# Differential attention on one core: scores of the first two tiles in one visit, v's product later, new order of three engines

### Which function is being tuned?

```
def one_block(args):
    qi, blk = args
    q_pos = blk * Q_BLOCK + jnp.arange(Q_BLOCK, dtype=jnp.int32)
    s = jnp.einsum('bqhcd,bkhcd->bhcqk', qi, k).astype(f32) * scale
    bias = rel_bias_table.astype(f32)[t5_bucket(key_pos[None, :] - q_pos[:, None])]
    s = s + bias.transpose(2, 0, 1)[None, :, None]
    mask = key_chunk[None, :] <= chunk_id(q_pos)[:, None]
    p = jax.nn.softmax(jnp.where(mask, s, -jnp.inf), axis=-1)
    wts = p[:, :, 0] - lam * p[:, :, 1]
    return jnp.einsum('bhqk,bkhe->bqhe', wts.astype(v.dtype), v)
...
o = rmsnorm(o, subln_g, SUBLN_EPS) * (1.0 - lam_init)
return o.reshape(B_, L, D_MODEL) @ w_o
```

### What was edited?

**TensorE.** `first_scores` makes tile 0 and tile 1 (and in a head with a group the meta tile) one after the other, into different columns of banks 4 and 5 (0, 144 and 416 on). The product with v follows two projection pieces later (after `fill(1, 0, 2)`) and waits until all of these were read. `o_sums` and tile 2's scores stand together. Steps 8 and 9 have their own lists: step 8 begins with the transposes of tile 3's weights, not with five blocks of the output product. `LATE_BANKS` ends in banks 2 and 0, so that no product waits for a bank, and the FFN's first part now waits for all eight sums in `h`.

**VectorE.** One `row_maxima` after the other for tiles 0 and 1; then `weights_lo("w3")`. At the end of a step `weights_lo("w2")` and the low parts of q and k come ahead of reading v. `combine(2)` comes before `weights_lo("w01")`. The split of k's weight tile (`t0 + 5`) moves from the end of a step to the start of the next, as `t0 + 1`. After attention, `y_lo` of columns 2 to 7 comes after all eight `add_late`.

**ScalarE.** `weights_hi("w2")` ahead of the high parts of q and k; the copies of the meta columns early in the next step, behind `weights_hi("w3")`; exponentials of tiles 0 and 1 together.

No operation is taken away or added, apart from one small memset on VectorE less at each of the two meta tiles. The diff comes in the order of the file: constants and numbering, TensorE, ScalarE, VectorE. Changes of form and VectorE's list of step 9 are cut.

```diff
 EARLY_BANKS = (0, 2, 0, 0, 2, 0, 2, 0)
-LATE_BANKS = (4, 6, 2, 0, 4, 6, 4, 6)
+LATE_BANKS = (4, 6, 2, 0, 4, 6, 2, 0)
+PAIR_AT = (0, META + P)
+META_AT = 2 * META + 3 * P
...
+    if isinstance(h, int):
+        order = (0, 1, QT, 2, 3) if h in GROUPS else (0, 1, 2, 3)
+        return h * QT + sum(g < h for g in GROUPS) + order.index(j)
...
-                        pe.wait_ge(s.h_ready, NB * hn + 4)
+                        pe.wait_ge(s.h_ready, NB * hn + (NB if r == R_FFN1 else 4))
...
+                if j > 1:
+                    pe.wait_ge(s.scores_read, tile_number(h, j))
+                elif j == 0:
+                    wait(pe, s.scores_read, tile_number(h - 1, QT - 1) + 1)
...
-                    col = part * HALF
+                    col = PAIR_AT[j] if j < 2 else part * HALF
...
+                score(h, par, 0)
+                score(h, par, 1)
+                if group_of(h):
+                    score_meta(h)
...
                     pe.wait_ge(s.qk_ready, h1 * 2 + 2)
-                    score(h1, par, 0)
-                fill(0, 4, 8, 5)
+                    first_scores(h1, par)
...
+                fill(1, 0, 2)
                 if old:
-                    if mid:
-                        pe.wait_ge(s.scores_read, tile_number(h1, 0) + 1)
+                    pe.wait_ge(s.scores_read, tile_number(h1, QT if group_of(h1) else 1) + 1)
                     pe.wait_ge(s.turned_lo, turn_number(h, "w3") + 1)
                     weights_times_v(h2)
...
-                fill(1, 0, 2, 2)
+                fill(1, 2, 6)
+                if old:
+                    banks67_free(h, "sums")
+                    o_sums(h2)
                 if mid:
                     if old:
                         pe.wait_ge(s.o_copied, h2 + 1)
-                    score(h1, par, 1)
-                fill(1, 2, 4, 2)
-                if old:
-                    banks67_free(h, "sums")
-                    o_sums(h2)
-                fill(1, 4, 6, 2)
-                if mid:
                     score(h1, par, 2)
-                fill(1, 6, 8, 2)
...
-                if mid and group_of(h1):
-                    score_meta(h1)
...
+                h, h1, h2 = HEADS, HEADS - 1, HEADS - 2
+                turn_last_weights(h2)
+                some_early(5)
+                pe.wait_ge(s.qk_ready, h1 * 2 + 2)
+                first_scores(h1, 0)
+                some_early(3)
+                pe.wait_ge(s.scores_read, tile_number(h1, QT) + 1)
+                pe.wait_ge(s.turned_lo, turn_number(h, "w3") + 1)
+                weights_times_v(h2)
+                pe.wait_ge(s.qkv_read, h1 * 3 + 3)
+                banks67_free(h, "v")
+                turn_v(h1)
+                some_early(4)
+                banks67_free(h, "sums")
+                o_sums(h2)
+                some_early(2)
+                pe.wait_ge(s.o_copied, h2 + 1)
+                score(h1, 0, 2)
+                some_early(4)
+                banks67_free(h, "w01")
+                turn_weights(h1, (0, 1)).then_inc(s.turned, 1)
+                pe.wait_ge(s.part_added, 2)
+                score(h1, 0, 3)
+                some_early(2)
+                banks67_free(h, "o")
+                spread_factors(h2)
+                some_early(4)
+                banks67_free(h, "w2")
+                turn_weights(h1, (2,)).then_inc(s.turned, 1)
+                some_early(3)
...
+                if mid:
+                    act.wait_ge(s.qk_ready, h1 * 2 + 2)
+                    act.activation(m.qkm_hi[:, :, ds(h1 * META, META)], m.qk_hi[:, :, 0:META], ACT.Copy)
+                    act.activation(m.qkm_lo[:, :, ds(h1 * META, META)], m.qk_lo[:, :, 0:META], ACT.Copy)\
+                       .then_inc(s.qk_meta_copied, 1)
+                    act.wait_ge(s.qkv_read, h1 * 3 + 3)
+                    act.activation(m.v_meta[:, ds(h1 * META, META)], m.v[:, 0:META], ACT.Copy).then_inc(s.v_meta_copied, 1)
...
                     exponentials(h1, 0)
+                    exponentials(h1, 1)
+                    if group_of(h1):
+                        exponentials(h1, QT)
...
+                if mid:
+                    weights_hi(h, "w2", 2, 2)
...
-                if mid:
-                    weights_hi(h, "w2", 2, 2)
...
+                dve.wait_ge(s.scores_done, tile_number(h, j if j > 1 else QT if group_of(h) else 1) + 1)
...
+                if mid:
+                    split_lo(t0 + 1, h, 4, SLOT)
+                    row_maxima(h1, par, 0)
+                    row_maxima(h1, par, 1)
+                    if group_of(h1):
+                        meta_maxima(h1)
+                if old:
+                    weights_lo(h, "w3", 3, 3, h2 if group_of(h2) else None)
                 if not (isinstance(h, int) and h <= 2):
                     o_lo(h - 3)
-                if old:
-                    weights_lo(h, "w3", 3, 3, h2 if group_of(h2) else None)
-                if mid:
-                    row_maxima(h1, par, 0)
-                if proj:
-                    split_lo(t0 + 2, h, 4, 512)
-                elif mid:
-                    split_lo(first["attn_out"] + 2, 0, 0, EARLY * P)
+                split_lo(t0 + 2, h, 4, 512)
                 if mid:
                     combine(h1, 0)
-                if proj:
...
+                    combine(h1, 1)
+                    if group_of(h1):
+                        combine(h1, QT)
...
+                read_projection(h, par, 0, m.q, HEAD_DIM ** -0.5)
...
-                    row_maxima(h1, par, 1)
...
+                    v_lo(h, h1)
+                split_lo(t0 + 3, h, 4, 512)
...
-                    combine(h1, 1)
                     row_maxima(h1, par, 2)
...
+                    dve.wait_ge(s.turned, turn_number(h, "w01") + 1)
+                    combine(h1, 2)
                     weights_lo(h, "w01", 0, 1)
-                    combine(h1, 2)
                     row_maxima(h1, par, 3)
...
-                if mid and group_of(h1):
-                    row_maxima(h1, par, QT)
-                if proj:
-                    read_projection(h, par, 2, m.v, 1.0)
-                    for c, x in enumerate((m.q, m.k)):
-                        dve.wait_ge(s.qk_hi_ready, h * 2 + (c + 1))
-                        dve.tensor_tensor(m.qk_lo[:, c, :], x[:, :], m.qk_hi[:, c, :].bitcast(F32), ALU.subtract)\
-                           .then_inc(s.qk_ready, 1)
+                if old and group_of(h2):
+                    om_lo(h2)
                 if mid:
                     weights_lo(h, "w2", 2, 2)
-                if mid and group_of(h1):
...
+                for c, x in enumerate((m.q, m.k)):
+                    dve.wait_ge(s.qk_hi_ready, h * 2 + (c + 1))
+                    dve.tensor_tensor(m.qk_lo[:, c, :], x[:, :], m.qk_hi[:, c, :].bitcast(F32), ALU.subtract)\
+                       .then_inc(s.qk_ready, 1)
+                read_projection(h, par, 2, m.v, 1.0)
...
+                h, h1, h2 = HEADS, HEADS - 1, HEADS - 2
+                out0 = first["attn_out"]
+                o_lo(h - 3)
+                split_lo(out0 + 1, 0, 0, EARLY * P)
+                row_maxima(h1, 0, 0)
+                row_maxima(h1, 0, 1)
+                meta_maxima(h1)
+                weights_lo(h, "w3", 3, 3)
+                combine(h1, 0)
+                add_early(0)
+                split_lo(out0 + 2, 0, 0, EARLY * P)
+                combine(h1, 1)
+                combine(h1, QT)
+                v_lo(h, h1)
+                add_early(1)
+                guess_factors(h2, h)
+                row_maxima(h1, 0, 2)
+                split_lo(out0 + 3, 0, 0, EARLY * P)
+                dve.wait_ge(s.turned, turn_number(h, "w01") + 1)
+                combine(h1, 2)
+                weights_lo(h, "w01", 0, 1)
+                add_early(2)
+                row_maxima(h1, 0, 3)
+                norm_rows(h2, h)
+                split_lo(out0 + 4, 0, 0, EARLY * P)
+                combine(h1, 3)
+                weights_lo(h, "w2", 2, 2)
+                add_early(3)
+                split_lo(out0 + 5, 0, 0, EARLY * P)
...
+                if d in (1, 4):
+                    y_lo(d // 3, Y_FFN1, ROW_FFN + 1, 0, TOK)
+                if d in (3, 6):
+                    split_lo(first["up1"] + d // 3 - 1, 0, 0, SLOT)
+            for d in range(2, NB):
+                y_lo(d, Y_FFN1, ROW_FFN + 1, 0, TOK)
```

213 lines of the change are left out of this document (98 added, 115 removed).

### Where does the old version spend its time?

How to read it: one execution, slowest core, us unless ns; L and a number is a source line. 1 busy time by engine, 2 the same in 40 slices (tenths; PEclk the granted TensorE clock), 3 DMA queues, 4 the chain that set the end, 5 groups by cost and what they waited for, 6 DMA issues and landing times.

```text
span 2056.4 us, 40288 instructions
## 1 busy us (share of the span) xinstructions
PE 2007.3 (98%) x15908; PEld 1944.4 (95%) x15908; DVE 1569.8 (76%) x2223; ACT 896.7 (44%) x1415; POOL 224.7 (11%) x337
## 2 busy tenths in 40 slices
PE   7999999999998999999999999999999999999998
PEld 7999999989887899999999999999999988999997
DVE  6797778767775779777968896687888757977794
ACT  6443334345554534333438764333343334433342
POOL 5000000422212200000051111000000151000000
PEclk8999999999998999999999999999999989999999
DMA  5423333332111223333336541223342422233332
GB/s 164 135 83 103 93 111 89 97 105 62 54 52 44 78 83 103 98 86 102 98 108 139 130 107 52 83 83 103 102 122 66 126 67 82 83 102 102 102 103 93
DMA packets 304528, 195.22 MB, mean 95 GB/s; under 512 B 7354, under 2 KB 297147, under 8 KB 304148
## 3 DMA queue, kind: packets, MB, share of 16 engines
q1 hardware_dynamic: 298972, 175.08, 29.8%
q0 software_dynamic: 4240, 14.09, 3.2%
q10 hardware_dynamic: 1192, 4.34, 0.5%
HBM read 179.45 MB, written 6.44 MB: 90 GB/s over the span
## 4 chain that ended last, share of the span: by engine, by line
PE 81%; DVE 9%; ACT 4%; issue 3%; DVEq 1%; POOLq 1%; DMA 0%; SPq 0%; ACTq 0%; POOL 0%
PE ps L924 38%; PE ps L1188 34%; PE ps L1041 2%; PE ps L1299 2%; PE ps L982 1%; DVE scores L2558 1%; ACT scores L1896 1%; PE ps L1025 1%; DVE w_lo L2149 1%; PE ps L1403 1%; DVE weights L2580 1%; POOLq L803 1%; POOLq L800 1%; DVE wt_lo L2594 0%; DVE y_lo L2155 0%
## 5 line engine op out<-in xcount | busy, mean ns | idle before, releaser
L1188 PE MATMUL ps<-t_lo,y_hi 128*128 128x264 f32 (+1 forms) x1008 | 285.7, 283 | 0.0
L1188 PE MATMUL ps<-t_lo,w_hi 128*128 128x264 f32 (+1 forms) x1008 | 285.7, 283 | 0.0
L1188 PE MATMUL ps<-t_hi,w_lo 128*128 128x264 f32 (+1 forms) x1008 | 285.4, 283 | 0.0
L1188 PE MATMUL ps<-t_hi,y_lo 128*128 128x264 f32 (+1 forms) x1008 | 285.3, 283 | 0.0
L1188 PE MATMUL ps<-t_hi,w_hi 128*128 128x264 f32 (+1 forms) x1008 | 285.1, 283 | 0.1
L1188 PE MATMUL ps<-t_hi,y_hi 128*128 128x264 f32 (+1 forms) x1008 | 284.8, 283 | 0.0
L1799 ACT ACTIVATE w_hi<-w_raw 128x1024 fp32r<-128x1024 f32 (+1 forms) x108 | 127.8, 1201 | 330.3 <-PE ps L924 194.1
L924 PE MATMUL ps<-hid_hi,w_hi 128*128 128x264 f32 (+1 forms) x1184 | 265.2, 296 | 0.4 <-DVE hid_lo L2444 0.4
L924 PE MATMUL ps<-hid_lo,w_hi 128*128 128x264 f32 (+1 forms) x1184 | 264.7, 296 | 0.0
L924 PE MATMUL ps<-hid_hi,w_lo 128*128 128x264 f32 (+1 forms) x1184 | 264.1, 295 | 0.0
L924 PE MATMUL ps<-y_hi,w_hi 128*128 128x264 f32 (+1 forms) x1088 | 246.3, 303 | 3.5 <-DVE q L2668 1.7
(11 more groups left out here) (342 smaller groups left out, 4384.0 us busy)
## 6 DMA issues: line engine op xcount, KB each, us to landing
w_raw<-in_ffn_w_gate SPq DMA_DIRECT2D x88, 512.0 KB, 5.0
w_raw<-in_ffn_w_up SPq DMA_DIRECT2D x88, 512.0 KB, 4.7
w_raw<-in_ffn_w_down SPq DMA_DIRECT2D x70, 512.0 KB, 4.3
w_raw<-in_ffn_w_down SPq DMA_DIRECT2D x24, 384.0 KB, 4.4
w_raw<-in_attn_w_qkv SPq DMA_DIRECT2D x16, 512.0 KB, 3.7
w_raw<-in_conv_w_in SPq DMA_DIRECT2D x16, 512.0 KB, 4.0
w_lo<-w_raw POOLq DMA_DIRECT2D x16, 512.0 KB, 5.1
w_raw<-in_attn_w_qkv SPq DMA_DIRECT2D x16, 256.0 KB, 2.8
```

The lines of the kernel that those rows point to most:

```text
L1188: mm = pe.matmul(ps[:, bank, 0:hw], w[:, at:at + P], b[:, t, k, 0:hw], start=k == 0 and n == 0, stop=k == 3 and n == 2)
```

### How fast was the old version?

| | us |
|---|---|
| median of 3 runs (2054.58 to 2057.99) | 2055.14 |
| the profiled execution's own time | 2058.21 |
| its span in the profile | 2056.4 |
| TensorE busy in the span | 2007.3 (98%) |
| VectorE busy | 1569.8 (76%) |
| ScalarE busy | 896.7 (44%) |
| GpSimd busy | 224.7 (11%) |

### Did it help?

Change in run time: -0.79%.

| | before | changed |
|---|---|---|
| median, us | 2054.86 (2053.34 to 2057.99, 4 runs) | 2039.28 (2036.12 to 2041.17, 4 runs) |
| the profiled execution | 2058.21, span 2056.4 | 2036.12, span 2034.4 |

The changed kernel takes 0.9921 of the time before, with a 95% interval of 0.9902 to 0.9940: 0.8% faster, 15.6 us between the medians, where 2039.6 was forecast. The time is right; part of the reasons is not.

What follows compares the result with a forecast made beforehand. TensorE, busy 98% of the span, was taken as the bound. Steps 1 to 7 (-9.3), steps 8 and 9 (-4.4) and attention's end (-1.8) sum to -15.5 us: median 2039.6 us, range 2032 to 2046 (chance 0.70).

Steps and rivals of the forecast that it cites:

- A step's end: Boundaries of steps 1/2 to 5/6: tile 2's weights first removes 6.0 us of `wtm` waits and 1.7 of clock, -7.7 us.
- Fewer visits: Scores between projection pieces, steps 1 to 8: 16 fewer visits at 0.15 us each, -2.4 us (0 to -3.2).
- The product later: Product with v moved later: hidden by 1.1 us; v's chain costs 0.2 in step 6, 0.1 in step 7, +0.3 us.
- One bank: Tiles 0 and 1 share a bank: tile 0's read starts only behind tile 1's scores, VectorE busy anyway, costing nothing.
- Norm factors: GpSimd's chain from the sums to `spread_factors`: +0.15 us in five steps, +0.7 in step 7, +1.45 (0 to 5).
- Meta tiles: Meta waits in steps 6 and 7 shrink, -1.5 us; step 6's meta scores newly wait for ScalarE's copies, +0.55.
- Steps 8 and 9: Idle falls from 9.3 to 7.6 us (-1.7), clock loss shrinks (-2.7): -4.4 us, between -8 and +1.
- the end, -1.8: Attention's last products: bank waits of 2.9 us become 1.1 us of the FFN waiting for the eighth addition.
- Rival 1: The small margins (k's low part 0.4, v's 0.2, GpSimd 0.1) fail: 2048 us (2045 to 2051), chance 0.17.
- Rival 2: At `o_sums` TensorE waits for v's low part, 2 us holes plus clock falls in seven steps: 2065 us, chance 0.04.
- Rival 3: Steps 8 and 9 give back the most, through VectorE's chain or a low clock: 2050 to 2055 us, chance 0.09.

Runs made afterwards that it cites:

- b_ends: Kernel before with only the new order at a step's end (tile 2's weights ahead of q, k and v); attention 285.8 us, median 2057.58 us, ratio 1.0004.
- a_ends_old: Changed kernel with the old order at a step's end (v, q and k ahead of tile 2's weights); attention 269.1 us, median 2042.49 us, ratio 0.9925.
- a_combine_old: Changed kernel with combine(h1, 2) back behind w01's low part; attention 269.5 us, median 2039.99 us, ratio 0.9916.
- b_combine: Kernel before with only combine(h1, 2) moved ahead of w01's low part on VectorE; attention 273.9 us, median 2044.13 us, ratio 0.9946.
- a_visits: Changed kernel with joined visits parted by one projection block, two more visits in each of seven steps; attention 272.4 us, median 2041.37 us, ratio 0.9931.
- a_g3: Changed kernel with add_early(2) ahead of tile 2's weights on VectorE in step 8; attention 263.4 us, median 2035.56 us, ratio 0.9907.
- b_ends_pv: Kernel before with the new order at a step's end and the product with v two blocks later; attention 287.2 us, median 2054.76 us, ratio 0.9994.

### Why was the prediction right, and where it was not?

**A step's end, -7.7: the effect right, the cause wrong.** All that was to be seen was seen: no wait for `wtm` in steps 2 to 6, 27.0 us a step, a full clock from 461 on. But the whole term was put down to the new order at the step's end, by the step "the wait goes. What is late next is the low part of k". With this order alone the product's reader is late next, 1.1 to 1.4 us in steps 3 to 6 of b_ends, and attention keeps its 285.8 us. An edit that the text put at nothing in these steps, `combine(h1, 2)` ahead of w01's low part, does by itself what the term claimed and more (11.9). In the changed kernel either is enough, the exchange (a_ends_old) or the order (a_combine_old), each in the company of the other edits; which of those the order needs was not tried one by one. The text followed the two engines only from tile 2's transposes on; the 0.91 us of VectorE's own waiting stood in its rows, unused.

**The size of a wait.** A boundary was booked at its listed 0.95. It gave 1.11: from tile 2's to tile 3's transposes it takes 4.46 us before (542.54 to 547.00) and 3.35 in b_combine (538.97 to 542.32). Five boundaries are so worth 6.8, not 6.0; from tile 2's to tile 3's transposes the five together lost 6.7. The clock behind the first gave 1.4, not 1.7: step 2 takes 12.13 us before from tile 3's transposes to the sums, the later steps 10.75.

**Fewer visits, -2.4:** too small. The rows gave 0.2 and the text took 0.15; at the 0.2 that a_visits shows the 16 give 3.2 to 3.4, at the edge of the stated bound.

**The product later, +0.3:** too small as a cost. Listed are waits of 0.18 and 0.21 at the sums of steps 6 and 7 (forecast 0.2 and 0.1), but the sums wait some 0.2 us in steps 2 to 5 too, where 0.2 to spare was reckoned. As a benefit missed: it carries the pairing.

**One bank, 0:** right. VectorE begins tile 0's maxima 0.9 us after both scores have ended, as it is busy until then. What the page "PSUM — Partial Sum Buffer" of the Trainium skill forbids, a read beside a write of the bank, the changed kernel does not do, and waiting for both scores costs it nothing.

**Norm factors, +1.45:** about 2.1. In step 7 the wait is listed with 0.59 and costs 0.8 (0.7 forecast; from the pair ahead to the second behind 2.40 instead of 1.57). In steps 2 to 6 none is listed, but the spread waits for GpSimd's diagonals in each, 0.25 us where 0.15 was booked. GpSimd was again slowed in one operation beside VectorE's wide split (rows below).

**Meta tiles, -1.5 and +0.55:** -1.5 listed, and a new wait of 0.63.

**Steps 8 and 9, -4.4, and the end, -1.8.** The waits came nearly to the tenth: 2.02, 1.25, 1.49, 0.19, 2.47 and 0.36 for 2.0, 1.3, 1.4, 0.1, 2.3 and 0.6 (7.7 together, where the text added up 7.6), and 1.1 before the FFN. The clock was mis-sized. Two short falls were expected, 2.7; there was one, of six pairs at 0.44 instead of 0.244, and it cost 1.0 by the comparison with a_g3. With 6.1 before, as estimated from the earlier trace rows, the clock gave 5.1 and not 3.4. Waits (12.2 to 8.9 with the end's) and clock make 8.4 of the 8.7.

**The rivals.** Rival 1, small margins: k's low part had 0.1 to spare instead of 0.4 and it held; those of v (0.2) and GpSimd (0.1) did not, at 0.2 to 0.25 us a step instead of the rival's 0.4. Rival 2, the chain through `o_sums`: 0.2, not 2, in each step. Rival 3, step 8: its holes came and the clock fell once. The forecast for the median came out 0.3 from the measured one with luck in it: attention gained 18.9 instead of 15.5, terms too small on both sides cancelled in part, and the medians of both kernels also carry the start and the rest.

The 10.2 us of steps 1 to 7 add up from rows: 6.7 at five boundaries, 1.4 of clock, 2.35 for joined visits and the later product in steps 1 to 5 (0.35 and four times 0.5), less 1.05 at the spread, and 0.8 in steps 6 and 7. What stays open: some 0.6 of the 2.35, since nine visits at 0.21 and four times 0.14 at the product, less four times 0.2 at the sums, give 1.7; how the 0.8 divides; and which edits the new order at the step's end needs beside it.

### To carry to other kernels

When a wait goes, follow the engine that was waited for through a whole round, and look for its own idle time: where that engine binds the loop, a new order of its work may only move the wait (b_ends, b_ends_pv), and a round gets shorter as its idle time gets less. A list of waits can leave out short ones: where a margin was close, measure from row to row. Before an edit with ten parts is credited to one, put each part alone into the old kernel and take it alone out of the new; the two tell different things where parts are redundant. And compare kernels by the stretch that was edited, between two instructions that all have, if the whole has more noise than the effect.
